# An eight-core encoder block in float32: first modulation row summed on VectorE, later modulation steps spread around the forget chain, other PSUM banks for one projection, the MLP bias by matmul

### What does this kernel compute?

```python
mod = c @ w_ada + b_ada                                   # 1024 -> 6 * 1024
sh1, sc1, gt1, sh2, sc2, gt2 = split(mod, 6)
h = rmsnorm(x, g_mix) * (1 + sc1) + sh1
proj = h @ w_in            # q, k, v of 8 stick-breaking heads | q, k, v of 8 forgetting heads | 8 forget logits
log_f = log_sigmoid(proj[..., 3072:] + b_f);  F = cumsum(log_f)
o_sb = stick_breaking(q_sb, k_sb, v_sb);  o_fx = softmax(q k / 8 + F_t - F_s, causal) @ v
g_sb, g_fx = split(sigmoid(h @ w_gate + b_gate), 2)
merged = g_sb * (o_sb @ w_out_sb) + g_fx * (o_fx @ w_out_fox)
x = x + gt1 * (merged @ w_o)
h = rmsnorm(x, g_mlp) * (1 + sc2) + sh2
u = square(relu(h @ w_ff1 + b_ff1))                       # 1024 -> 4096
x = x + gt2 * (u @ w_ff2 + b_ff2)
out = rmsnorm(x, g_final)
```

### What was edited?

Five edits:

1. `sc1` is summed on VectorE in eight steps like the other rows (`ada_sum_sc`), and TensorE keeps 8 one-column matmuls of it. TensorE's fill-in matmuls (`keep_warm`) become 512 columns of bfloat16 and there are 24, 12 and 8 of them where there were 10 of 128 columns in float32; 6 instead of 2 ahead of the MLP. GpSimd no longer subtracts quarters 1 to 3: VectorE does. ScalarE's table for the square root is loaded ahead.
2. Six of the late steps move ahead of the forget chain's VectorE part, `LATE_AHEAD` goes from 12 to 14, and the last `mod_sums` moves from behind the first fox scores to behind the first fox values.
3. `out_fx` is made in banks 2 and 3 and `g3` in bank 5; `g3`'s first half comes ahead of `out_fx`, which waits no more for `a_copied`, and the order around the merge changes.
4. `b_ff1` is loaded once as 8 rows (16 KB), split into hi and lo, and added by two matmuls of 8 rows and 512 columns at the head of each chunk.
5. Relu and square of a chunk are two ScalarE instructions (`square_hidden`); VectorE has only the subtraction of it.

```diff
-LATE_AHEAD = 12
+LATE_AHEAD = 14
-LO_ON_POOL = (1, 2, 3)
+LO_ON_POOL = ()
...
-        G_BANKS = (1, 0, 3, 3)
+        G_BANKS = (1, 0, 3, 5)
+        FOX_BANKS = (2, 3)
...
 # TensorE, start
-            for k in range(KT - 2):
-                scale1_tile(k)
+            keep_warm(3, WARM)
             turn_x(0)
-            scale1_tile(KT - 2)
-            scale1_tile(KT - 1).then_inc(scale1_summed, 1)
-            keep_warm(3, WARM)
+            keep_warm(3, WARM // 2)
+            pe.wait_ge(scale1_used, KT)
+            mod_sums(1, 0, ada_sum_sc).then_inc(scale1_summed, 1)
+            keep_warm(3, WARM // 3)
...
 # TensorE, fox scores
-            pe.wait_ge(ada_used, 5 * KT)
-            mod_sums(MOD_BANKS[3], 0, ada_sum[3]).then_inc(mod_summed, 1)
             for p in range(PAIRS, 2 * PAIRS - 1):
...
                 values(p)
+                if p == PAIRS:
+                    pe.wait_ge(ada_used, 5 * KT)
+                    mod_sums(MOD_BANKS[3], 0, ada_sum[3]).then_inc(mod_summed, 1)
...
 # TensorE, fox output
             turn_probs(7)
-            pe.wait_ge(a_copied, 2)
+            own_dense("g3", G_BANKS[3], 0, 4)
+            pe.wait_ge(wT_copied, 6 * PAIRS)
             for kt in range(PAIRS - 1):
                 fox_out(kt, 0)
             values(7)
-            pe.wait_ge(wT_copied, 6 * PAIRS)
-            own_dense("g3", G_BANKS[3], 0, 4)
+            own_dense("g3", G_BANKS[3], 4, KT)
             fox_out(PAIRS - 1, 0)
-            own_dense("g3", G_BANKS[3], 4, KT)
-            for kt in range(PAIRS):
-                fox_out(kt, 1)
+            fox_out(0, 1)
+            fox_out(1, 1)
...
 # TensorE, MLP
             for ch in range(FF_CHUNKS):
+                if ch == 0:
+                    pe.wait_ge(b1_ready, 1)
+                for part in range(2):
+                    pe.matmul(ps[:, ch % 4, :], b1_pick[:, ch, :], b1_split[part][:, :], start=part == 0, stop=False)
...
 # ScalarE
+            act.wait_ge(w_used, done_after("out_fx"))
+            A(b1_pick[:, :, :], ident[0:FF_CHUNKS, 0:FF_CHUNKS].unsqueeze(2).broadcast_to([FF_CHUNKS, FF_CHUNKS, P]), ACT.Copy
+              ).then_inc(b1_hi_made, 1)
+            act.wait_ge(b1_loaded, 16)
+            A(b1_split[0][:, :], b1_raw[:, :], ACT.Copy).then_inc(b1_hi_made, 1)
...
+            def square_hidden(ch):
+                act.wait_ge(w_used, FIRST["ff1"] + 4 * ch + 4)
+                if ch >= 2:
+                    act.wait_ge(u_turned, ch - 1)
+                A(u_nat[ch % 2][:, :], ps[:, ch % 4, :], ACT.Relu).then_inc(u_clipped, 1)
+                act.wait_ge(u_clipped, ch + 1)
+                A(u_nat[ch % 2][:, :], u_nat[ch % 2][:, :], ACT.Square).then_inc(u_made, 1)
...
 # VectorE
+            for k in range(KT):
+                dve.wait_ge(ada_in[k], 16)
+                ck = cols[:, ROW_C + k:ROW_C + k + 1]
+                if k == 0:
+                    V.tensor_scalar(ada_sum_sc[:, :], ada_first[:, k, :], ck, None, ALU.mult).then_inc(scale1_used, 1)
+                else:
+                    dve.wait_ge(scale1_used, k)
+                    V.scalar_tensor_tensor(out=ada_sum_sc[:, :], in0=ada_first[:, k, :], scalar=ck, in1=ada_sum_sc[:, :],
+                                           op0=ALU.mult, op1=ALU.add).then_inc(scale1_used, 1)
...
             for hf in range(2):
+                if hf:
+                    late_steps(4, 6)
...
+            late_steps(6, 10)
             dve.wait_ge(f_act, 5)
...
-            late_steps(4, 12)
+            late_steps(10, 14)
...
+            dve.wait_ge(b1_hi_made, 2)
+            V.tensor_tensor(b1_split[1][:, :], b1_raw[:, :], b1_split[0][:, :].bitcast(F32), ALU.subtract).then_inc(b1_ready, 1)
```

More of the change, by code:

```diff
@@ L198, in build_block @@
     k_f = at("k_f", R_KF, [6, PAIRS, T], BF16)
-    bias_row = [at(f"bias_row{b}", R_B + 2 * b * KB if b < 2 else R_O + 2 * b * KB, [P, HALF], F32) for b in range(BIAS_ROWS)]
+    b1_raw = at("b1_raw", R_B, [FF_CHUNKS, HALF], F32)
+    b1_split = [at(f"b1_{s}", R_B + o * KB, [FF_CHUNKS, HALF], F32R) for s, o in (("hi", 2), ("lo", 0))]
+    b1_pick = at("b1_pick", R_O + 4 * KB, [FF_CHUNKS, FF_CHUNKS, P], F32R)
     m_split = [at(f"m_{s}", R_OWN + 4 * n * KB, [P, KT, OWN], F32R) for n, s in enumerate(("hi", "lo"))]
@@ L268, in build_block @@
         w_hi_made, w_lo_pool, w_lo_dve, w_used = (sem(n) for n in ("w_hi_made", "w_lo_pool", "w_lo_dve", "w_used"))
-        bias_loaded = [sem(f"bias_loaded{b}") for b in range(BIAS_ROWS)]
+        b1_loaded, b1_hi_made, b1_ready = sem("b1_loaded"), sem("b1_hi_made"), sem("b1_ready")
         gate_bias_loaded = sem("gate_bias_loaded")
-        pack_turned, cols_made, bias_sc1_made = sem("pack_turned"), sem("cols_made"), sem("bias_sc1_made")
+        pack_turned, cols_made = sem("pack_turned"), sem("cols_made")
         ada_used, mod_summed, mod_made = sem("ada_used"), sem("mod_summed"), sem("mod_made")
@@ L520, in keep_warm @@
                 for _ in range(n):
[L521 to L532, removed]
-            for k in range(KT - 2):
-                scale1_tile(k)
+                    pe.matmul(ps[:, bank, :], ident_b[:, :], ident_b[:, :].unsqueeze(1).broadcast_to([P, 4, P]),
+                              start=True, stop=True)
+            keep_warm(3, WARM)
             turn_x(0)
-            scale1_tile(KT - 2)
-            scale1_tile(KT - 1).then_inc(scale1_summed, 1)
-            keep_warm(3, WARM)
+            keep_warm(3, WARM // 2)
+            pe.wait_ge(scale1_used, KT)
+            mod_sums(1, 0, ada_sum_sc).then_inc(scale1_summed, 1)
+            keep_warm(3, WARM // 3)
             sb_values(0, 0, KT // 2)
@@ L755, in out_tile @@
                     quarter_ready(i)
-                mm = three(ps[:, hf, :], own(o_split, src_k), weights(i, HALF * hf, HALF), kt == 0, kt == PAIRS - 1)
+                bank = FOX_BANKS[hf] if name == "out_fx" else hf
+                mm = three(ps[:, bank, :], own(o_split, src_k), weights(i, HALF * hf, HALF), kt == 0, kt == PAIRS - 1)
                 if hf == 1:
@@ L805, in _ @@
             spread_row(0, 0, 4)
-            spread_row(0, 1, 5)
+            fox_out(2, 1)
+            fox_out(3, 1)
+            pe.wait_ge(a_copied, 2)
+            spread_row(0, 1, 1)
             spread_row(1, 0, 2)
@@ L882, in _ @@
                         quarter_ready(i)
-                    mm = three(ps[:, ch % 4, :], own(h2_split, k), weights(i, HALF * (k % 2), HALF), k == 0, k == KT - 1)
+                    mm = three(ps[:, ch % 4, :], own(h2_split, k), weights(i, HALF * (k % 2), HALF), False, k == KT - 1)
                     if k % 2 == 1:
@@ L1208, in _ @@
             hi_quarters(56, 57)
-            for ch in range(BIAS_ROWS):
-                load_hidden_bias(ch)
+            act.wait_ge(w_used, done_after("out_fx"))
[3 more added lines that the diff above has]
+            A(b1_split[0][:, :], b1_raw[:, :], ACT.Copy).then_inc(b1_hi_made, 1)
             copy_row(4, row_sh, 2)
@@ L1349, in _ @@
             scaled_lo(0)
-            invert_rms(1, 2)
+            lo_quarters(1, 2)
+            invert_rms(1)
+            lo_quarters(2, 4)
+            invert_rms(2)
             scale_x(1)
@@ L1641, in merge @@
                     dve.wait_ge(gate_on, 3)
[L1642 removed]
+                settle(V.tensor_tensor(gates[:, 1, piece(n)], ps[:, 2:4, :].rearrange("p a b -> p (a b)")[:, piece(n)],
                                        gates[:, 1, piece(n)], ALU.mult))
@@ L1720, in _ @@
                 ahead = FIRST["ff1"] + AHEAD + 4 * ch
[L1721 to L1731 removed]
+                lo_quarters(ahead, ahead + 2)
                 if ch:
                     hidden_lo(ch - 1)
[L1734 removed]
+                lo_quarters(ahead + 2, ahead + 4)
             ahead = FIRST["ff1"] + AHEAD + 4 * FF_CHUNKS
```

93 lines of the change are left out of this document (37 added, 56 removed).

### What does the profiler show before the change?

How to read it: one execution, slowest core, us unless ns; L and a number is a source line. 1 busy time by engine, 2 the same in 40 slices (tenths; PEclk the granted TensorE clock), 3 DMA queues, 4 the chain that set the end, 5 groups by cost and what they waited for, 6 DMA issues and landing times.

```text
span 518.7 us, 5921 instructions; the slowest of 8 cores (499.1 to 518.7 us)
## 1 busy us (share of the span) xinstructions
PE 471.3 (91%) x2351; PEld 390.6 (75%) x2351; DVE 334.4 (64%) x414; ACT 245.9 (47%) x339; POOL 34.6 (7%) x61
## 2 busy tenths in 40 slices
PE   4999999998999999999499999996977996979995
PEld 4998888886888877788377778775757775757895
DVE  0024699966766684297348534448469996989994
ACT  0329762856525630610224333347276754666681
POOL 1014011000100002012110000000000000000000
PEclk9999999999999999999869799999989798999998
DMA  6999341659533377328995210149599999999951
GB/s 180 296 314 212 119 138 44 179 137 259 136 83 81 82 182 249 117 77 251 276 335 170 97 40 1 40 117 366 165 294 286 237 261 270 302 317 281 371 222 40
DMA packets 49991, 98.86 MB, mean 191 GB/s; under 512 B 4426, under 2 KB 12696, under 8 KB 49964
## 3 DMA queue, kind: packets, MB, share of 16 engines
q1 hardware_dynamic: 41820, 72.43, 47.0%
q0 software_dynamic: 6272, 22.65, 14.7%
q10 hardware_dynamic: 1872, 3.41, 2.5%
HBM read 97.90 MB, written 0.57 MB: 190 GB/s over the span
## 4 chain that ended last, share of the span: by engine, by line
PE 67%; DMA 13%; DVE 10%; ACT 7%; issue 2%; SPq 0%; DVEq 0%; ACTq 0%
PE ps L461 17%; PE ps L463 16%; PE ps L462 16%; DMA w_raw<-w_ff 6%; PE ps L527 5%; DMA w_raw<-w_in 5%; PE ps L646 4%; DVE w_lo L1310 4%; ACT w_hi L919 2%; PE ps L632 2%; ACT sq_junk L950 1%; PE ps L477 1%; DMA ada_first<-w_ada 1%; DMA w_raw<-w_gate 1%; DVE ada_sum L1290 1%
## 5 line engine op out<-in xcount | busy, mean ns | idle before, releaser
L1310 DVE TENSOR_TENSOR w_lo<-w_raw,w_hi 128x1024 fp32r<-128x1024 f32 x117 | 138.8, 1220 | 35.3 <-ACT w_hi L919 33.6
L919 ACT ACTIVATE w_hi<-w_raw 128x1024 fp32r<-128x1024 f32 x120 | 124.3, 1057 | 68.5 <-DMA w_raw<-w_ff 31.2
L461 PE MATMUL ps<-w_hi,h_hi 128*128 128x512 f32 x192 | 78.6, 409 | 1.7 <-DVE w_lo L1310 1.1
L463 PE MATMUL ps<-w_hi,h_lo 128*128 128x512 f32 x192 | 76.3, 397 | 0.0
L462 PE MATMUL ps<-w_lo,h_hi 128*128 128x512 f32 x192 | 76.1, 396 | 0.0
L461 PE MATMUL ps<-h_hi,w_hi 128*128 128x512 f32 x128 | 53.0, 414 | 1.0 <-DVE w_lo L1310 1.0
L462 PE MATMUL ps<-h_lo,w_hi 128*128 128x512 f32 x128 | 51.8, 405 | 0.0
L463 PE MATMUL ps<-h_hi,w_lo 128*128 128x512 f32 x128 | 51.7, 404 | 0.0
L461 PEld LDWEIGHTS ps<-w_hi,h_hi 128*128 128x128 f32 x192 | 36.9, 192 | 10.4 <-DVE w_lo L1310 2.0
L463 PEld LDWEIGHTS ps<-w_hi,h_lo 128*128 128x128 f32 x192 | 36.8, 192 | 8.2
L462 PEld LDWEIGHTS ps<-w_lo,h_hi 128*128 128x128 f32 x192 | 37.1, 193 | 7.1
(11 more groups left out here) (217 smaller groups left out, 775.4 us busy)
## 6 DMA issues: line engine op xcount, KB each, us to landing
w_raw<-w_ff SPq DMA_DIRECT2D x64, 512.0 KB, 12.6
w_raw<-w_in SPq DMA_DIRECT2D x24, 512.0 KB, 8.2
ada_late<-w_ada POOLq DMA_DIRECT2D x24, 512.0 KB, 6.8
w_raw<-w_gate SPq DMA_DIRECT2D x16, 512.0 KB, 7.8
ada_first<-w_ada SPq DMA_DIRECT2D x8, 512.0 KB, 11.4
x_in<-x SPq DMA_DIRECT2D x8, 512.0 KB, 16.9
ada_ring<-w_ada POOLq DMA_DIRECT2D x8, 512.0 KB, 5.4
ada_mid<-w_ada POOLq DMA_DIRECT2D x8, 512.0 KB, 5.4
```

Source lines behind the costliest of these rows:

```text
L461: pe.matmul(dst, a[0], b[0], start=start, stop=False)
L463: return pe.matmul(dst, a[1], b[0], start=False, stop=stop)
L919: A(w_hi[s][:, :], w_raw[s][:, :], ACT.Copy).then_inc(w_hi_made, 1)
L1310: V.tensor_tensor(w_lo[s][:, :], w_raw[s][:, :], w_hi[s][:, :].bitcast(F32), ALU.subtract).then_inc(w_lo_dve, 1)
```

### How fast was the old version?

| | |
|---|---|
| Time, median of 3 runs | 517.52 us (517.45 to 518.37) |
| Time of the profiled execution | 520.48 us |
| Its span (slowest core, 7) and the spans of the others | 518.7 us; 499.1 to 515.1 us |
| TensorE busy | 471.3 us, 91% of the span |
| VectorE, ScalarE, GpSimd busy | 334.4, 245.9, 34.6 us |
| HBM read | 97.9 MB, 190 GB/s over the span |
| Mean granted TensorE clock of core 7 | 0.960 |

### Did it help?

The kernel now needs 3.2% less time.

| | |
|---|---|
| Time after | median 503.07 us of four executions (499.83 to 549.57); 500.9 by the ratio |
| Time before, beside it | 517.65 us (517.45 to 518.37) |
| Ratio to the kernel before | 0.9676 (0.9637 to 0.9715) |
| The same kernel once more, in a later comparison | 0.9715 (0.9674 to 0.9755), 504.22 us |

The execution of 549.57 us was disturbed and is in the median, but not in the ratio. The gain is 16.8 us by the first comparison and 14.8 by the second, against a forecast of 28.5. The profiled execution's slowest core is core 1, span 501.2 us. All rows of "after" are of core 1 unless a sentence says otherwise.

A forecast was written before the change was run, and what follows sets the result against it. The prediction took the kernel as bound by TensorE; gains of 8.0 + 7.5 + 3.8 + 2.0 + 7.0 = 28.3 us from 520.5, less 3.0 for the profiled run's excess over the median, gave 489 us, range 482 to 502.

The forecast's parts named there:

- Start: Kernel start: first modulation summed on VectorE brings the second tile's products earlier; 8.0 us, bounds 3 and 8.5.
- what is won early stays won: Whole span: beyond five places TensorE is dense with relative waits only, so early gains reach the end.
- Rival (d): Start: products run at the lower clock beyond their cover, 5 us lost, 494 us; chance 0.08.
- Queries: Forgetting heads' queries: late loads leave while DMA is idle, so fewer meet the quarters; 7.5 us, bounds 4 and 10.
- rival (b): Queries: late loads still meet the quarters, 3.5 us lost and the low clock stays, 494 us; chance 0.13.
- Last sums: Modulation sums moved behind pair 4's values: wait, slow sums and low-clock products go; 3.8 us, bounds 2 and 4.
- Fox output to the residual: Fox output and `wo`: two waits go, but VectorE's list lets the residual start only 2.0 us earlier; bounds 0 and 5.
- rival (e): Fox output keeps its 5 us, 486 us; chance 0.07.
- MLP: MLP chunks: waits for `u_nat` and low-clock products go, bias products cost 3.7 us; 7.0 us, bounds 1 and 8.5.
- (a): MLP: the loads set its pace, it gains only 1 us, 495 us; chance 0.12.
- (c): MLP: ScalarE becomes its bound, squares standing behind waits for loads, 502 us; chance 0.09.
- (f): Whole kernel slower: a denser TensorE is granted less clock, 527 us at 0.88; chance 0.03.

The follow-up runs named there:

- x_start: Kernel before with the first part alone (first modulation summed on VectorE, three subtractions moved there, wider warming products): ratio 0.9888.
- x_late: Kernel before with the second part alone (late steps around the forget chain, last sums behind the values of pair 4): ratio 0.9918.
- y_hold: Changed kernel with the last eight late tiles held back until quarter 28 is split, their steps moved behind it: 497.09 us.
- y_res: Changed kernel with bias choosing rows and split on GpSimd, quarters 56 and 57 subtracted ahead of the residual: 497.47 us.
- x_mlp: Kernel before with the fourth and fifth part alone (bias by two 8-row products, relu and square on ScalarE): ratio 0.9995.
- x_fox: Kernel before with the third part alone (fox output in its own banks, gate's products first, order around it): ratio 0.9919.
- z_steps: z_warm with late steps 18 and 19 done on VectorE around the first keys of pair 4: 491.46 us, ratio 0.9504.
- y_sqdve: Changed kernel with relu and square on VectorE again, an instruction each, bias still by products: 500.35 us, ratio 0.9656.
- z_warm: z_all with 12 warming products instead of 6 ahead of the MLP: 497.19 us, ratio 0.9569.
- z_all: Changed kernel with y_res's edits, one 40-row bias product per chunk, last six late tiles held until quarter 28 is split: 497.32 us.

### Why was the forecast 12 us off?

The forecast's direction was right and its time was not; 500.9 us lies inside the range, beyond the forecast's own 484 to 492. Term by term, forecast against the marks of the list above:

- **Start: 8.0, measured 8.0 at the second tile and 5.6 at the forget chain.** The steps of the walk held to 0.8 us. The sentence that failed is "what is won early stays won": 2.4 us (1.7 in x_start) go before 230 us. No run was made on its cause. From 60 to 205 us the profiled core waits 4.7 us in the changed kernel, 4.0 of them for `w_lo`, and 3.1 before, so part of the loss is waiting for weights. Rival (d) did not occur: the granted clock was 0.77 from 20 to 30 us, ahead of the first product, and 1.00 from there on.
- **Queries: 7.5, measured 0.6.** This is the step that failed, and it is rival (b). The count of late loads was right: 3.5 were to meet the quarters, 3.3 did. What it was to bring was wrong. From its old issue at 244.36, quarter 28 was to land near 253, 8.6 us later; it took 13.0 (14.76 on the profiled core), and 11.5 in x_late, where the start stays. The 8.6 us are what the quarter takes with no late tile beside it (y_hold: 7.1, and 8.8 on the profiled core). And the sum went by quarter 28, while quarters 26 and 27, with late tiles still beside them, landed 2.0 and 2.3 us later after their issue than before (0.5 and 1.1 in x_late). On the clock the forecast looks right, 252.74 for 253 and the keys at 257.95 for 256.9, but by luck: the start had moved the issue from 244.36 to 237.98. The earlier start is the smaller part of the miss: x_late alone wins 2.2 us here, so 5.3 of the 7.5 are missing without it, and the whole change 0.6 (1.4 in its second profile). y_hold, where eight tiles keep away, wins 7.4. That is the size that I had claimed for the change, and it hangs on the order of the DMAs, not on VectorE's idle time.
- **Last sums: 3.8, measured 2.9 (2.5 in x_late).** The low clock and the 0.8 us wait went. The probabilities were to "just meet" TensorE; they came 1.1 us late on the profiled core, since the fifth late step waited for its load until 286.3.
- **Fox output to the residual: 2.0, measured 6.3 - 3.1 = 3.2.** `b_pick`, `b_hi` and the subtraction took 1.04, 0.62 and 0.68 us, forecast 1.06, 0.6 and 0.7: 8 partitions are no cheaper than 128. They hold the residual back, and with the two subtractions between its pieces they cost 2.9 us (y_res). The size of each was right; that they could stand elsewhere was not weighed. They belong to edit 4: x_mlp loses 4.1 us here and x_fox nothing. Counted so, the fox output brings 6.3 for 2.0 (rival (e)), and the edits of the MLP 3.8 - 3.1 = 0.7 for 7.0.
- **MLP: 7.0, measured 3.8.** The mis-sized term is the bias pair: 0.87 us a chunk, 7.0 in all, against 3.7. The waits for `u_nat` went as forecast (9.9 us on the profiled core before; on the others 3.1 to 9.0, so the slowest core had promised more than the median core could give). TensorE's wait for `h_nat` grew from 2.8 to 3.4 us. Chunks are 6.78 us apart (forecast 6.6); ScalarE was to be 90% busy and is at 96 to 100% from 400 to 420 us and at 70 to 83% from 420 to 460.
- **Rivals.** (a) and (c) did not occur: neither loads nor ScalarE pace the MLP. (f) went the other way: the slowest core's mean granted clock rose from 0.960 to 0.964, and in z_steps all cores have 0.974 to 0.991.

The forecast had given edit 5 a price, 2.8 us in its favour, against the rule in the Trainium skill, "ScalarE: Activation LUTs", rules for kernel authors, to take VectorE for relu and multiplication. y_sqdve shows neither in the time: 500.35 us with the pair on VectorE, 500.9 with it on ScalarE. At these sizes, in float32 and with TensorE pacing, the place of the pair makes no difference that the intervals can tell.

What stays open is the 2.4 us between 40 and 230 us, why quarters 26 and 27 lose as much beside the late tiles as they do, and the remaining 2.9 us wait for quarters in z_steps.

### What carries over to other kernels?

Forecast every landing relative to its issue, the first quarters as well as the last, and ask what else is in flight at each: taking two of five competing tiles away helped only the last quarter, keeping all away helped all of them. If an earlier stage wins time, every transfer behind it is issued earlier too, so a landing that agrees on the clock says nothing. When two queues compete, give the tiles that are needed last the later place by a wait on what is needed first (here one wait and a few moved steps, with the warming products, took 497.5 us to 491.5). An edit whose own stage gains may lose as much in the preparation that it puts on a chain just ahead, as the MLP's bias did; move the preparation to an idle engine.

### What did the runs show of the hardware?

- A small product between large ones costs more than its columns: two products of 8 rows and 512 columns take 0.66 us between neighbours of 0.23, and the chunk grows by 0.87; one product of 40 rows takes 0.43, and the chunk grows by 0.60 (6.51 against 5.91).
- Six more warming products of 512 columns ahead of the MLP, in a place where TensorE otherwise stood for 1.4 us, and the granted clock of the stretch is 1.00 instead of 0.83 (z_warm and z_all): the products behind them take 0.23 us instead of 0.43.
- A 512 KB tile of one queue beside the other queue's tiles: quarter 28 took 13.0 us to land with 3.3 late tiles beside the quarters and 7.1 with none, all eight cores loading.
